# Retention heads: cosine products taken from the accumulators, value products released bank by bank, both gate panels first in the merges

### What is the reference?

```python
q_r = rotary(q_r.reshape(B, S, RET_HEADS, RET_QK_DIM), pos)     # t1*cos - t2*sin | t1*sin + t2*cos
k_r = rotary(k_r.reshape(B, S, RET_HEADS, RET_QK_DIM), pos) * (RET_QK_DIM ** -0.5)
ret = retention(q_r, k_r, v_r.reshape(B, S, RET_HEADS, RET_V_DIM), log_gamma)  # (q k^T * decay) v
ret = head_group_norm(ret).reshape(B, S, RET_V) * jax.nn.silu(g_r)
...
branch_a = jnp.matmul(ret.astype(dt), p_ret[l]).astype(jnp.float32)
branch_b = jnp.matmul(sb.astype(dt), p_sb[l]).astype(jnp.float32)
merged = jax.nn.sigmoid(gate_a) * branch_a + jax.nn.sigmoid(gate_b) * branch_b
x = x + jnp.matmul(merged.astype(dt), w_out[l]).astype(dt)
```

### What does the change do?

Three parts. First, VectorE multiplies the query and the key by the cosine directly from the accumulators, into two new tiles (which lie where `sw_lo` lies), once ScalarE has copied them out and before the swapped halves have landed; VectorE, no longer ScalarE, then frees the accumulators. Second, the semaphore `rw_ready` goes up once for each of the three pieces of the retention weights' low part instead of once for all, and TensorE's value products wait for one piece more per query block. Third, a merge's turn computes gate a, gate b, branch a, branch b, in all four layers. The other lines are counts that follow from these.

```diff
         self.sv_lo = place.put("sv_lo", [P, TB, S_DH], F32R)
         self.rv_lo = place.put("rv_lo", [P, TB, R_DV], F32R)
         self.sw_hi = place.put("sw_hi", [P, TRI], F32R)
+        low = place.cursor
         self.sw_lo = place.put("sw_lo", [P, TRI], F32R)
+        place = Region(nc, low, o_rest)
+        self.rq_cos = place.put("rq_cos", [P, S])
+        self.rk_cos = place.put("rk_cos", [P, S])
 
         place = Region(nc, o_u + 4 * S * 4, o_rest)
         self.ro = place.put("ro", [P, TB, R_DV])
...
             def merge(l, gates, ga, gb, wa, wb):
                 with at.loop(KT, panel=4) as n:
                     panel(gates, l, n + ga)
+                    panel(gates, l, n + gb)
                     panel(wa, l, n)
-                    panel(gates, l, n + gb)
                     panel(wb, l, n)
 
             def project(l, w):
...
             def z_scores(a):
                 pe.wait_ge(s["sk_lo_ready"], at.at("r", times=2) + (a + 1))
                 if a == 0:
-                    pe.wait_ge(s["rw_ready"], at.at("r", 2))
+                    pe.wait_ge(s["rw_ready"], at.at("r", times=3) + 4)
                 for qb in ZORDER:
                     tok, n = slice(qb * P, qb * P + P), (qb + 1) * P
                     product(zt[qb], m.stq_hi[:, tok], m.stq_lo[:, tok], m.stk_hi[:, 0:n], m.stk_lo[:, 0:n],
...
                 mm.then_inc(s["rs_done"], 1)
 
             def r_values():
-                pe.wait_ge(s["rw_ready"], at.at("r", 2))
                 pe.wait_ge(s["rv_ready"], at.at("r", 1, times=2))
                 for qb in range(TB):
+                    if qb < 3:
+                        pe.wait_ge(s["rw_ready"], at.at("r", times=3) + (qb + 2))
                     o = (qb % 2) * R_DV
                     for sb in range(qb + 1):
                         w = SOFF[sb] + (qb - sb) * P
...
             def merge():
                 with at.loop(KT, panel=4, acc=4):
                     h_gemm()
+                    h_gemm()
                     pe.wait_ge(s["branch_a"], at.at("merge", 1, times=KT))
                     gemm(m.a_hi, m.a_lo)
-                    h_gemm()
                     pe.wait_ge(s["branch_b"], at.at("merge", 1, times=KT))
                     gemm(m.b_hi, m.b_lo)
                 at.add("merge")
...
             def r_qk_out(dst):
                 c = panel_done()
                 own(activation(dst[:], acc[c][:], ACT.Copy))
-                act.sem_inc(acc_free[c], 1)
+                act.sem_inc(s["rqk_copied"], 1)
 
             def r_values_out(half):
                 act.wait_ge(s["rvT_done"], at.at("r", times=2) + (half + 1))
...
                 with at.loop(KT, panel=4, acc=4, u=1, own=2):
                     act.wait_ge(s["u_ready"], at.at("u", 1))
                     sigmoid_out(m.sig_a, s["sA_ready"], free=True)
+                    sigmoid_out(m.sig_b, s["sB_ready"], free=True)
                     skip_panel()
-                    sigmoid_out(m.sig_b, s["sB_ready"], free=True)
                     skip_panel()
                     at.add("u")
 
...
                 with at.loop(R_HEADS, panel=12, acc=12, r=1, own=ACT_R) as i:
                     sigmoid_tables()
 
-                    act.wait_ge(s["rw_ready"], at.at("r", 1))
+                    act.wait_ge(s["rw_ready"], at.at("r", times=3) + 1)
                     act.dma_start(m.dec[:], t["decay"][:, bass.ds(i, 1)].squeeze(1)).then_inc(s["dec_in"], 16)
                     r_qk_out(m.rq)
                     rotate_halves(m.rrq, m.rq, s["rotq2_in"], 64)
...
                 with at.loop(KT, panel=4, acc=4, u=1, own=4) as n:
                     dve.wait_ge(s["sA_ready"], at.at("u", 1))
                     take_panel()
+                    take_panel()
                     c = panel_done()
                     own(tt(m.sig_a[:], acc[c][:], m.sig_a[:], ALU.mult))
                     dve.sem_inc(acc_free[c], 1)
                     dve.wait_ge(s["sB_ready"], at.at("u", 1))
-                    take_panel()
                     c = panel_done()
                     own(tt(m.sig_b[:], acc[c][:], m.sig_b[:], ALU.mult))
                     dve.sem_inc(acc_free[c], 1)
...
                 dve.sem_inc(s["so_free"], 1)
                 dve.sem_inc(s["branch_b"], 1)
 
+            def r_cosines(which, dst):
+                dve.wait_ge(s["rqk_copied"], at.at("r", times=2) + (which + 1))
+                c = take_panel()
+                own(tt(dst[:], acc[c][:], m.cos[:], ALU.mult))
+                dve.sem_inc(acc_free[c], 1)
+
+            def r_rotated(x, rot, x_cos):
+                own(tt(rot[:], rot[:], m.sin[:], ALU.mult))
+                own(tt(x[:], x_cos[:], rot[:], ALU.add))
+
             def r_weights():
                 dve.wait_ge(s["rs_done"], at.at("r", 1))
                 dve.wait_ge(s["dec_in"], at.at("r", 1, times=16))
...
             def r_weights_low():
                 for i, (o, n) in enumerate(ST_BANKS):
                     dve.wait_ge(s["rw_hi_ready"], at.at("r", times=3) + (i + 1))
-                    ins = tt(m.sw_lo[:, o:o + n], m.om[:, o:o + n], m.sw_hi[:, o:o + n].bitcast(F32), ALU.subtract)
-                ins.then_inc(s["rw_ready"], 1)
+                    tt(m.sw_lo[:, o:o + n], m.om[:, o:o + n], m.sw_hi[:, o:o + n].bitcast(F32),
+                       ALU.subtract).then_inc(s["rw_ready"], 1)
 
             def r_statistics():
                 dve.wait_ge(s["rpv_done"], at.at("r", 1))
...
             with at.loop(DEPTH, panel=PANELS_L2, acc=PANELS_L2 - PANELS_D - 2 * PANELS_DOWN, norm=2, proj4=6,
                          r=R_HEADS, u=KT, up=32, own=DVE_L2):
                 with at.loop(R_HEADS, panel=12, acc=12, r=1, own=DVE_R) as i:
+                    dve.wait_ge(s["table_in"], 32)
+                    r_cosines(0, m.rq_cos)
+                    r_cosines(1, m.rk_cos)
                     dve.wait_ge(s["rotq2_in"], at.at("r", 1, times=32))
-                    dve.wait_ge(s["table_in"], 32)
-                    rotate(m.rq, m.rrq, m.cos, m.sin, None)
+                    r_rotated(m.rq, m.rrq, m.rq_cos)
                     split(m.rq_hi[:], m.rq_lo[:], m.rq[:], s["rqk_ready"])
                     dve.wait_ge(s["rotk2_in"], at.at("r", 1, times=32))
-                    rotate(m.rk, m.rrk, m.cos, m.sin, None)
+                    r_rotated(m.rk, m.rrk, m.rk_cos)
                     split(m.rk_hi[:], m.rk_lo[:], m.rk[:], s["rqk_ready"])
-                    at.add("panel", 3)
-                    at.add("acc", 3)
+                    at.add("panel")
+                    at.add("acc")
                     stick_query_low(0)
                     r_values_low(0)
                     at.add("panel")
```

More of the change, by code:

```diff
@@ L185 @@
 DVE_B = 28
-DVE_L2 = 190
-DVE_R = 31
+DVE_L2 = 198
+DVE_R = 33
 class Region:
@@ L409 @@
 rv_hi_ready trig_ready trigT_done
-rom_ready rw_hi_ready
+rom_ready rw_hi_ready rqk_copied
 """.split()
```

### Where does the old version spend its time?

How to read it: one execution, slowest core, us unless ns; L and a number is a source line. 1 busy time by engine, 2 the same in 40 slices (tenths; PEclk the granted TensorE clock), 3 DMA queues, 4 the chain that set the end, 5 groups by cost and what they waited for, 6 DMA issues and landing times.

```text
span 3314.9 us, 47247 instructions
## 1 busy us (share of the span) xinstructions
PE 3228.5 (97%) x15800; PEld 2700.1 (81%) x15800; DVE 1442.4 (44%) x2211; ACT 832.2 (25%) x1829; POOL 1819.5 (55%) x1028
## 2 busy tenths in 40 slices
PE   6999999999999999999999999999999999999999
PEld 5887888887887888878888888888888888888887
DVE  5777563136776551156665113111266661131011
ACT  4554431014553430022222002101122220021021
POOL 3444455655444546654544666666555555656664
PEclk9999999999999999999999999999999999999999
DMA  3222222222222222232222222222322222222222
GB/s 104 83 89 78 78 92 86 98 100 82 85 85 77 83 82 95 95 114 80 80 85 70 95 96 99 97 96 95 106 77 86 77 82 95 95 95 95 96 96 101
DMA packets 89647, 298.32 MB, mean 90 GB/s; under 512 B 12592, under 2 KB 13488, under 8 KB 89552
## 3 DMA queue, kind: packets, MB, share of 16 engines
q1 hardware_dynamic: 75024, 273.12, 24.8%
q10 hardware_dynamic: 14528, 23.90, 2.4%
HBM read 282.23 MB, written 2.13 MB: 86 GB/s over the span
## 4 chain that ended last, share of the span: by engine, by line
PE 90%; DVE 6%; issue 2%; DMA 1%; ACT 1%; DVEq 0%; ACTq 0%; POOL 0%; SPq 0%; POOLq 0%
PE bank L554 28%; PE bank L556 27%; PE bank L555 27%; PE bank L657 1%; PE bank L770 1%; PE bank L690 1%; PE bank L714 1%; DVE xn L1470 1%; PE bank L652 1%; DVE yq L1631 1%; DVE yk L1631 1%; DVE sw_lo L1784 1%; PE bank L803 1%; PE bank L703 0%; PE bank L666 0%
## 5 line engine op out<-in xcount | busy, mean ns | idle before, releaser
L535 POOL TENSOR_SCALAR w_hi<-raw 128x1024 fp32r<-128x1024 f32 x512 | 565.1, 1104 | 1429.8 <-DMA raw<-in_w_in 975.2
L538 POOL TENSOR_TENSOR w_lo<-raw,w_hi 128x1024 fp32r<-128x1024 f32 x512 | 1254.8, 2451 | 42.7
L554 PE MATMUL bank<-h_lo,w_hi 128*128 128x512 f32 (+1 forms) x2912 | 1134.7, 390 | 19.0 <-DVEq L1632 12.3
L556 PE MATMUL bank<-h_hi,w_hi 128*128 128x512 f32 (+1 forms) x2912 | 1119.3, 384 | 0.0
L555 PE MATMUL bank<-h_hi,w_lo 128*128 128x512 f32 (+1 forms) x2912 | 1118.3, 384 | 0.0
L554 PEld LDWEIGHTS bank<-h_lo,w_hi 128*128 128x128 f32 x2912 | 551.9, 190 | 125.6 <-issue 15.0
L556 PEld LDWEIGHTS bank<-h_hi,w_hi 128*128 128x128 f32 x2912 | 551.3, 189 | 109.4
L555 PEld LDWEIGHTS bank<-h_hi,w_lo 128*128 128x128 f32 x2912 | 552.0, 190 | 102.2
L1492 DVE TENSOR_TENSOR x<-x,bank 128x512 f32<-128x512 f32 x64 | 44.0, 688 | 391.0 <-PE bank L556 390.7
L554 PE MATMUL bank<-w_lo,up_hi 128*128 128x512 f32 x512 | 199.6, 390 | 0.0
L556 PE MATMUL bank<-w_hi,up_hi 128*128 128x512 f32 x512 | 199.2, 389 | 0.0
(11 more groups left out here) (283 smaller groups left out, 4454.0 us busy)
## 6 DMA issues: line engine op xcount, KB each, us to landing
raw<-in_w_in SPq DMA_DIRECT2D x288, 512.0 KB, 3.3
raw<-in_w_up SPq DMA_DIRECT2D x64, 512.0 KB, 3.3
raw<-in_w_down SPq DMA_DIRECT2D x64, 512.0 KB, 3.2
raw<-in_w_out_a SPq DMA_DIRECT2D x16, 512.0 KB, 3.2
raw<-in_w_out_b SPq DMA_DIRECT2D x16, 512.0 KB, 3.3
raw<-in_w_o SPq DMA_DIRECT2D x16, 512.0 KB, 3.2
raw<-in_p_ret SPq DMA_DIRECT2D x16, 512.0 KB, 3.3
raw<-in_p_sb SPq DMA_DIRECT2D x16, 512.0 KB, 3.2
```

Of the source, the lines that this page charges most:

```text
L535: nc.gpsimd.tensor_scalar(m.w_hi[:, slot], m.raw[:, slot], 1.0, 0.0, ALU.mult, ALU.add).then_inc(s["w_step"], 1)
L538: nc.gpsimd.tensor_tensor(m.w_lo[:, slot], m.raw[:, slot], m.w_hi[:, slot].bitcast(F32), ALU.subtract).then_inc(s["split"], 1)
L554: nc.tensor.matmul(dst, hi, rhs_lo, start=first, stop=False, **more)
L556: return nc.tensor.matmul(dst, hi, rhs_hi, start=False, stop=last, **more)
```

### How fast was the old version?

| | before |
|---|---|
| median of 3 runs | 3318.11 us (3314.04 to 3320.51) |
| the profiled execution's own time | 3316.72 us |
| its span in the profile | 3314.9 us |
| TensorE (PE) matmuls busy | 3228.5 us, 97% |
| VectorE (DVE) busy | 1442.4 us, 44% |
| ScalarE (ACT) busy | 832.2 us, 25% |
| GpSimd (POOL) busy | 1819.5 us, 55% |
| mean granted TensorE clock | 0.994 |

### What was expected?

TensorE is busy for nearly the whole span, so only its idle or slow time can return. The scores, clock, value products and branch terms sum to about 16 us, less one for surfacing waits: 3303 us, range 3296 to 3312.

### Did it help?

About level: a run takes 0.45% less time than it did.

The changed kernel took 3302.37 us (median of 5 runs, 3295.14 to 3304.0) against 3316.6 us before (5 runs, 3313.21 to 3320.51): a ratio of 0.9955, 95% interval 0.9943 to 0.9968, or 14.2 us less, between 10.6 and 18.9.

A forecast was written before the change was run, and what follows sets the result against it.

The forecast's parts named there:

- The wait for the branch: Before the first branch panel of the two merges: a gate panel of eight products lies between, returning all 4.2 us.
- The value products: Second block, six heads: block 0 starts on the first piece while later ones arrive, returning 4.5 of 5.4 us.
- The retention scores: First head of each layer: cosine products move into VectorE's idle time, returning some 6.5 of 7.1 us of TensorE's waits.
- The chain shortens by 3.7 us: VectorE's operations after the swapped halves land: without the cosine products of 2.17 and 1.52 us they take 3.7 us less.
- The clock: After the longer scores wait TensorE ran at 0.60 of its clock for 3.5 us; without the wait, 1 to 2 us return.
- waits that surface: Small TensorE waits appearing behind the old ones: one us taken off the sum of about 16 us.
- The slower way: VectorE reaches the cosine products late, TensorE's third panel waits 2.77 us in all eight heads: 3325 us; slower given 0.05.

### Why the time came out as forecast, and where the steps did not

The main cause of the 14.2 us (3316.6 to 3302.37 us) is that three waits of TensorE in the second block became shorter: that for the key's low part ahead of the retention scores fell from 7.1 to 2.6 us, that for the low part of the retention weights from 5.4 to 1.7 us, and that for the retention branch ahead of the merges from 4.2 us to none. Each of the three edits made alone shortened its own wait by about as much and left the other two within 0.8 us of what they were: with the cosine products moved alone the key's wait fell to 2.5 us and the kernel took 4.0 us less, with the value products released piece by piece alone the weights' wait fell to 1.2 us and the kernel took 2.2 us less (not to be told from zero by time alone), and with both gate panels first alone the branch's wait went and the kernel took 4.7 us less. In the trace all three waits had one origin: ahead of each, operations of VectorE on the awaited tile stood beside GpSimd's passes over the weight panels, and took up to 2.9 us where they take 0.4 to 0.7 us by themselves.

- The wait for the branch: the forecast put a gate panel of eight products between, longer than the 2.2 us wait, and counted all 4.2 us. Right, in the trace and with that edit alone.
- The value products: 4.5 of 5.4 us were forecast from starting on the first piece while the later ones arrive; 3.7 came back (4.2 with that edit alone). Right in mechanism; waits of at most 0.5 us stay.
- The retention scores: the step that failed is the size of its first term. "The chain shortens by 3.7 us", the sum of the two cosine products that leave it (2.17 and 1.52 us), was to give back 6.5 of 7.1 us. It shortened by 1.2 us in the first head of layer three (16.5 to 15.3) and by 3.3 us in that of layer four (16.6 to 13.3), and 4.5 us came back. The two durations were no property of these products: 0.69 us is such an operation's own time, the rest was waiting for GpSimd, for the query a subtraction of 2.39 us, for the key the shorter first pass of 1.10 us. With the products gone, GpSimd's passes met the next operations. In layer three's chain four operations were held by a subtraction before and four after; in layer four four before and three after. With GpSimd's subtraction replaced by a one-input pass (1.09 in place of 2.45 us; other low parts; one run), the same chain took 8.5 us and TensorE's wait was gone, which shows that GpSimd and not the count of operations set its length. The Trainium skill, SBUF — State Buffer, section Who interferes with whom, states this contention as a hold for the whole instruction; the trace agrees, at 2.2 to 2.9 us for the operations held.
- The clock: 1 to 2 us were forecast because the scores would no longer run slowly behind a wait. That failed, because the wait did not go: behind the remaining 2.6 us, from 1487.20 to 1490.60, TensorE still ran at 0.52 of its full clock, near its lower level (1.2 of 2.4 GHz). With the one-input pass on GpSimd, where no wait was left, the same scores ran at 1.00; but they did so in layer four of the kernel before too, behind a wait of 3.0 us. The 2.9 us that the matmuls were busy less lie elsewhere, in part in a stretch of the first block that no edit touches (0.50 before, 1.00 after); that the change brought them is not shown.
- One us was taken off for waits that surface. All waits other than the three came to 1.0 us more: that for the normalised input grew by 2.5 us, the rest shrank by 1.5. Of the 2.5 us, 1.9 come from one operation in layer three that began 0.01 us behind the start of a GpSimd subtraction, where it had begun 0.07 us ahead of it: 3.45 us in place of 1.28. So this size came out right by the chance of that meeting.
- The slower way, TensorE held at its third panel because VectorE frees the accumulators late, did not come about: no such wait is in the profile.

So the forecast time of 3303 us was met partly by luck. The three waits gave 12.4 of the 15.2 us that were forecast (the scores 2.0 too little, the value products 0.8), the clock gave nothing where it was to give 1 to 2 us, and 2.9 us of shorter matmuls, which the forecast had not placed where they came, made up for it; the interval of the measurement, 10.6 to 18.9 us, is wide enough for either sum. Where the cosine products read from mattered little: with them taken from the copied tiles at the same early place, the kernel had the ratio 0.9950 to the kernel before, against 0.9955, and the wait for the key was 2.3 us.

### What carries over to other kernels?

Before counting an operation's duration as what its removal returns, compare it with the same shape elsewhere: here the same shape took 0.69 us and 2.17 us, the longer one was waiting for another engine, and with it gone the next operation waited in its place (four held operations before, four after in one layer and three in the other). Where TensorE is busy for 97% of the span, each wait in its list is a separate ceiling; here edits at three of them added up within the noise (10.9 us one by one, 14.2 together), as each wait kept about its size when another was edited away. Order work so that a product that needs nothing new stands ahead of one that waits.

### What did the runs show of the hardware?

- A VectorE product or sum of 128x512 on SBUF tiles took 0.69 us by itself, up to 2.89 us when it started inside a GpSimd two-input subtraction, and 1.52 us inside GpSimd's one-input pass of 1.10 us; with an accumulator as one input, all 16 cosine products took 0.69 us. A one-input VectorE operation (`rq_hi`) was held as well: 2.51 us against 0.43.
- In the one place where the order of the two turned round, the later one took longer: VectorE's normalising operation 0.07 us ahead of GpSimd's subtraction took 1.28 us and the subtraction 3.45; 0.01 us behind it, 3.45 us and the subtraction 2.38.
- Replacing GpSimd's two-input pass (2.45 us) by a one-input pass (1.09 us) over the weights took 48.9 us off the kernel in one run, more than three times what the change itself brought. 3.3 of the 48.9 us lie in the opening wait, which differs as much between profiles of kernels that split alike (18.8 and 22.0 us).
- After a wait of 2.6 us TensorE ran the retention scores at 0.52 of its clock; in the kernel before, after a wait of 3.0 us in layer four, the granted clock was 1.00 (2417.00 to 2420.40). The length of the wait alone did not decide it.
